# A hybrid decoder layer on eight cores: another order of dilated-attention groups, and the first output projection spread over more units

**Profile.** The page is one execution under the profiler, slowest core; times in us unless marked ns, Lnnn a source line. Parts: engine busy times, 40 slices in busy tenths (PEclk is TensorE's granted clock), DMA queues, the critical chain, the costliest instruction groups (busy, mean ns, idle before and its releaser), DMA issues.

```text
span 1725.3 us, 33555 instructions; the slowest of 8 cores (1708.4 to 1725.3 us)
## 1 busy us (share of the span) xinstructions
PE 1609.0 (93%) x10873; PEld 795.6 (46%) x11056; DVE 1096.8 (64%) x1665; ACT 805.1 (47%) x1063; POOL 664.3 (39%) x971
## 2 busy tenths in 40 slices
PE   3899998989999967999999999999999999999996
PEld 1445454555545534444444444444444444444443
DVE  0344445665666767794794794794794794794773
ACT  0355556665666845551541541542542542542450
POOL 1000000000000225375475575575565565565534
PEclk9899999999999788999999999999999999999999
DMA  9567867877685442971531531541541541531421
GB/s 143 104 139 130 165 136 174 185 153 176 161 190 126 157 147 57 261 212 46 208 125 59 197 133 50 199 144 50 196 147 50 196 135 62 195 100 64 155 74 49
DMA packets 100107, 235.08 MB, mean 136 GB/s; under 512 B 22368, under 2 KB 70624, under 8 KB 84448
## 3 DMA queue, kind: packets, MB, share of 16 engines
q1 hardware_dynamic: 72448, 199.37, 34.9%
q0 software_dynamic: 27488, 33.56, 14.5%
HBM read 228.70 MB, written 49.28 MB: 161 GB/s over the span
## 4 chain that ended last, share of the span: by engine, by line
PE 77%; DMA 8%; issue 6%; DVE 4%; POOL 3%; ACT 2%; SPq 1%; DVEq 0%; ACTq 0%; POOLq 0%
PE pall L641 29%; PE pall L662 16%; PE pall L510 6%; PE pall L608 6%; PE pall L542 5%; PE pall L557 5%; PE pall L577 4%; DMA sb_tabA<-etab 3%; PE pall L537 3%; DMA sb_wo<-w_o 2%; POOL sb_xr L967 1%; DMA sb_xb<-x_d 1%; DVE sb_pt L871 1%; DMA sb_wu<-wup_d 1%; PE pall L532 1%
## 5 line engine op out<-in xcount | busy, mean ns | idle before, releaser
L641 PE MATMUL pall<-sb_hT,sb_wu 128*128 128x512 bf16 x2746 | 618.3, 380 | 8.5 <-DMA sb_wu<-wup_d 3.1
L641 PEld LDWEIGHTS pall<-sb_hT,sb_wu 128*128 128x128 bf16 x2816 | 274.7, 98 | 333.0 <-issue 7.2
L778 ACT ACTIVATE sb_ys<-pall,sb_cst 128x512 f32<-128x512 f32 x352 | 254.2, 773 | 305.5 <-PE pall L641 283.9
L718 ACT ACTIVATE sb_pt<-pall 128x1024 bf16<-128x1024 f32 (+1 forms) x236 | 238.4, 1016 | 189.6 <-PE pall L577 187.6
L662 PE MATMUL pall<-sb_wd,sb_gT 128*128 128x512 bf16 x1383 | 303.9, 379 | 1.4
L1033 POOL TENSOR_TENSOR sb_gT<-sb_ys 128x512 bf16<-128x512 f32 x176 | 191.9, 1091 | 128.6 <-ACT sb_ys L758 128.6
L662 PEld LDWEIGHTS pall<-sb_wd,sb_gT 128*128 128x128 bf16 x1408 | 136.6, 98 | 163.9 <-issue 2.8
L916 DVE SCALAR_TENSOR_TENSOR sb_ys<-pall,sb_cst,sb_ys 128x512 f32<-128x512 f32 x176 | 131.3, 746 | 79.4 <-ACT sb_ys L778 78.5
L758 ACT ACTIVATE sb_ys<-sb_ys 128x512 f32<-128x512 f32 x176 | 110.6, 629 | 128.5 <-POOL sb_ys L1045 126.7
L967 POOL TENSOR_TENSOR sb_xr<-sb_xr,sb_gb 128x1024 f32<-128x1024 f32 x64 | 151.3, 2363 | 43.5 <-DVE sb_xr L818 43.0
L608 PE MATMUL pall<-sb_pt,sb_ones 128*64 128x128 bf16 (+1 forms) x1488 | 163.4, 277 | 0.0
(11 more groups left out here) (75 smaller groups left out, 1524.0 us busy)
## 6 DMA issues: line engine op xcount, KB each, us to landing
sb_wu<-wup_d SPq DMA_DIRECT2D x88, 1024.0 KB, 5.0
sb_xb<-x_d SPq DMA_DIRECT2D x24, 1024.0 KB, 7.8
sb_xr<-x SPq DMA_DIRECT2D x32, 512.0 KB, 6.0
y<-sb_xr SPq DMA_DIRECT2D x31, 512.0 KB, 2.7
wup_d<-w_up POOLq DMA_DIRECT2D x11, 1024.0 KB, 22.2
sb_xb<-xT POOLq DMA_DIRECT2D x8, 1024.0 KB, 16.1
x_d<-sb_xb SPq DMA_DIRECT2D x8, 1024.0 KB, 5.5
accT_d<-sb_oT SPq DMA_DIRECT2D x64, 128.0 KB, 5.8
```

The lines of the kernel that those rows point to most:

```text
L641: mm = pe.matmul(pall[:, pair_banks(u)[half], :], lhsT=wu[k % NWU][:, kc, off + half * 128:off + half * 128 + 128], rhs=hT[t % 2][:, kc, : ...
L718: act.activation(out=pt[i % NPT][:, :, lo:512], in_=pall[:, SLOT_BANK[("S", i)]:SLOT_BANK[("S", i)] + 2, lo:512], func=AF.Exp, scale=0.125 ...
L778: act.activation(out=ys[n % NY][:, half, 0:TT], in_=pall[:, pair_banks(PAIRS_T * t + i)[half], :], func=AF.Identity, scale=col(C_CW + cc * ...
```

**Old kernel.**

| | us |
|---|---|
| median of three runs | 1720.64 (1720.59 to 1725.70) |
| profiled execution: span of the slowest core | 1725.3 |
| fastest core of that execution | 1708.4 |
| TensorE busy | 1609.0 (93%) |
| VectorE busy | 1096.8 (64%) |
| ScalarE busy | 805.1 (47%) |
| GpSimd busy | 664.3 (39%) |

**Computes.**

```python
D_MODEL = 1024; BATCH = 8; SEQ = 4096; HEAD_DIM = 64; D_FF = 2816
B_PATTERNS = ((128, 1), (512, 4), (2048, 16))      # (window, dilation)

def mixer_b(qb, kb, vb):                            # 8 heads, (B,S,512) -> (B,S,512)
    for (w, r) in B_PATTERNS:
        ...                                         # banded attention over every r-th key, ALiBi
        outs.append(...); lses.append(...)
    wts = softmax(stack(lses), axis=0)
    return sum(wts[..., None] * stack(outs), axis=0)

def reference(x, w_in, norm_a_g, norm_b_g, sinks_a, w_o, ln1_g, ln1_b,
              w_up, conv_w, conv_b, w_down, ln2_g, ln2_b):
    proj = x @ w_in
    qa, ka, va, qb, kb, vb = split(proj)
    oa = rms_norm(mixer_a(qa, ka, va, sinks_a), norm_a_g)   # window of 128 keys, with sinks
    ob = rms_norm(mixer_b(qb, kb, vb), norm_b_g)
    mix = concatenate([oa, ob], axis=-1) @ w_o
    h = layer_norm(ALPHA * x + mix, ln1_g, ln1_b)
    u = causal_dwconv(h @ w_up, conv_w, conv_b)
    gate, val = u[..., :D_FF], u[..., D_FF:]
    ff = (gelu(gate) * val) @ w_down
    return layer_norm(ALPHA * h + ff, ln2_g, ln2_b)
```

**Patch.** In each pair of the second mixer, tiles 0 to 3 now come directly behind the four groups of dilation 16 that cover the first half of the sequence, and tiles 4 to 7 behind the other four. In the last pair this makes the first tile ready earlier; its squares now stand at units 15 to 20, the row sums at 21, and its eight projections at units 22 to 36, two apart, with the layer norm and the transposes every four units. The output weights are loaded through two float32 buffers in place of one, by GpSimd's queue in place of SyncE's, the first two of them ahead of the end of the query and key projections. The buffers lie over memory that is free once the first mixer has ended, which moves what lies behind them; the first two loads of up-projection weights therefore wait for the last unit of dilation 16 of the last pair and stand at unit 32.

```diff
@@ attention_units @@
         for n in range(2):
             for c in range(4):
                 group(p, "r16", n, c, (16,))
-        for t in range(NTT):
-            group(p, "b", t, 0, (1, 4))
+            for t in range(4 * n, 4 * n + 4):
+                group(p, "b", t, 0, (1, 4))
@@
 FIRST_ROWS = [(LAST_PAIR + at, kind, i) for at, kind, i in
-              [(26 + i // 2, "sq", i) for i in range(4)] + [(29, "rms", 0)] + [(30 + i, "wo", i) for i in range(8)] +
-              [(32 + 2 * s, "ln1a", s) for s in range(4)] + [(33 + 2 * s, "ln1b", s) for s in range(4)] +
-              [(36 + 2 * s, "hb", s) for s in range(4)] + [(38 + 2 * s, "tr", s) for s in range(4)]]
+              [(15, "sq", 0), (16, "sq", 1), (17, "sq", 2), (20, "sq", 3), (21, "rms", 0)] +
+              [(22 + 2 * i, "wo", i) for i in range(8)] + [(25 + 4 * s, "ln1a", s) for s in range(4)] +
+              [(26 + 4 * s, "ln1b", s) for s in range(4)] + [(28 + 4 * s, "hb", s) for s in range(4)] +
+              [(29 + 4 * s, "tr", s) for s in range(4)]]
@@ memory @@
-            wo32 = sb(ab, "wo32", [128, D], F32)
...
                 acc32 = sb(st, "acc32", [128, 2, S], F32)
+                wo32 = [sb(st, f"wo32_{i}", [128, D], F32) for i in range(2)]
...
-            live = NPT * 2048 + 8192 + 4096 + 4096 + 4096 + 4096 + 4608 + 24576 + 8192 + 8192 + 2 * VROW + 4096 + 6144
-            sb(st, "pad2", [128, live // 2 - NJ * TT - NJ * D - 2 * 4096 - 2 * 4096], BF16)
...
-        wo_in = sem("wo_in")
+        wo_in = [sem(f"wo_in{i}") for i in range(2)]
@@ vector, E of a tile @@
-                        if t == 0:
-                            dve.wait_ge(r16_act, 8 * (p - 4) + 8)
-                            dve.wait_ge(r16_dve, 8 * (p - 4) + 8)
+                        if t % 4 == 0:
+                            dve.wait_ge(r16_act, 8 * (p - 4) + t + 4)
+                            dve.wait_ge(r16_dve, 8 * (p - 4) + t + 4)
@@ gpsimd @@
+            def load_wo(kc):
+                if kc >= 2:
+                    pool.wait_ge(wo_scaled, kc - 1)
+                pool.dma_start(out=wo32[kc % 2][:], in_=w_o_v[:, kc, :]).then_inc(wo_in[kc % 2], 16)
+
+            pool.wait_ge(mask_done, NA)
+            for k in range(4):
+                pool.wait_ge(vst_out[k], 16 * NTT)
+            load_wo(0)
+            load_wo(1)
             pool.wait_ge(qk_mm, NQ)
             for kc in range(8):
-                pool.wait_ge(wo_in, 16 * (kc + 1))
-                pool.tensor_scalar(out=wo_bf[:, kc, :], in0=wo32[:], scalar1=col(C_GATT + kc), scalar2=1.0, op0=ALU.mult,
+                pool.wait_ge(wo_in[kc % 2], 16 * (kc // 2 + 1))
+                pool.tensor_scalar(out=wo_bf[:, kc, :], in0=wo32[kc % 2][:], scalar1=col(C_GATT + kc), scalar2=1.0, op0=ALU.mult,
                                    op1=ALU.mult).then_inc(wo_scaled, 1)
+                if kc + 2 < 8:
+                    load_wo(kc + 2)
@@ sync @@
-                elif kind == "S" and LAST_PAIR - 2 <= i < LAST_PAIR + 6:
-                    kc = i - LAST_PAIR + 2
-                    if kc > 0:
-                        sp.wait_ge(wo_scaled, kc)
-                    sp.dma_start(out=wo32[:], in_=w_o_v[:, kc, :]).then_inc(wo_in, 16)
+                elif kind == "S" and i == LAST_PAIR + 32:
+                    sp.wait_ge(wup_cast, 16 * 11)
+                    sp.wait_ge(pv_mm, last_unit(9) + 1)
+                    for k in range(2):
+                        load_wu(k)
...
                         for s in range(NSUB):
                             load_x(0, s)
-                        sp.wait_ge(wup_cast, 16 * 11)
-                        sp.wait_ge(pv_mm, LAST_PAIR + 12)
-                        for k in range(2):
-                            load_wu(k)
```

**After the run.** Run time stayed within half a per cent, up by 0.24%.

| | before | changed |
|---|---|---|
| median of 20 runs, us | 1722.71 | 1728.61 |
| ratio to the kernel before, with 95% interval | 1 | 1.0024 (1.0015 to 1.0033) |
| profiled execution, slowest core, us | 1725.3 | 1730.0 |

The medians take in every run, slow ones too; the ratio compares the fast runs alone. By the ratio the change made the kernel about 4 us slower (0.0024 x 1722); forecast were 11 us less.

What follows compares the result with a forecast made beforehand. TensorE was taken as nearly full before the last pair's projections, then held by their chain of matmul and VectorE additions. Saving 6 (wait) plus 7 (spreading) less 2 (ramp) gave 1720.6 - 11 = 1709 us, range 1700 to 1719.

Steps and rivals of the forecast that it cites:

- The wait for the load of attention output (`at`): Last pair: ScalarE's squares wait for `at`, landing at 612.9 us behind the weight loads; early loads remove about 6 us.
- The first 22 units of the last pair: Start of the last pair, 565 to 609 us: 22 units at 2.0 us each, taken from the stretch 560 to 600.
- 16 units with eight projections: Last pair, after the first 22 units: spread projections at 5.5 us for two units, 44 us against 51 today.
- the last units and the tail: End of the last pair: five units, 10 us, and 4 us of tail, ending at 667 us against 678.
- the whole sum of 102 us: Last pair from 565 to 667 us: 44 us, 44 us, 10 us and 4 us of tail.
- Seven us from spreading the projections: Last pair: eight projections in consecutive units cost about 4.4 us each; spreading them was to save 7 us.
- The three pairs of heads before the last stay the same: Second mixer before the last pair: no gain or loss counted; the change was placed at about 565 to 680 us.
- The strongest rival: All four pairs: dilation-4 values needed at unit 6, not 14, stall TensorE 4 x 8 us, 1741 us; slower overall 0.07.

**Why the prediction was wrong.**

**The main cause.** In the changed kernel GpSimd's eight passes over the first tile's rows (gain and offset of the first layer norm, some 2.6 us each) run beside VectorE's attention masks and in front of the transposes, and the forecast had no term for them. With these passes cut to 8 of 1024 columns the changed kernel ran at 0.9942 (0.9921 to 0.9964) of the kernel before instead of 1.0024, and the last pair of heads, which carries these rows, took 101.5 us instead of 116.8. The same cut in the kernel before saved 8.2 us of the last pair. So the passes cost 15.3 us after the change and 8.2 before it: 7 us more.

**How the passes cost time.** First, masks wait. A bf16 mask takes 0.69 us; in the changed kernel those that start during a pass take 2.2 to 2.8 us and end about 0.55 us after the pass. A mask that starts 0.23 us ahead of a pass takes its usual 0.68 us. Seven masks were lengthened by 13.8 us in all, against three by 5.2 us before. The values and sums that read a mask's output, and VectorE's next additions, stand behind it. By the Trainium skill, "SBUF — State Buffer", section "Who interferes with whom", a VectorE instruction with two SBUF inputs contends with a GpSimd instruction that reads SBUF, because its second input comes through the shared read interface. The traces agree: the mask has two SBUF inputs and waits (2.83 us), while the addition with one input in PSUM stays at 0.75 us. Second, the chain normalised rows, two passes, cast on ScalarE, transposes on TensorE had only three units of room. TensorE was idle for 12.5 us before the transposes, against 3.4 with the passes cut. With the casts and transposes three and four units later the last pair took 113.2 us, 3.6 less. Third, TensorE's granted clock: between 600 and 660 us its median over the cores was 0.84 in the changed kernel, 0.89 before and 0.94 with the passes cut. On one core it was 0.52, nearly the lower level of 1.2 GHz, from 655 to 660 us, right behind 5 us in which TensorE was busy for 1.01 us. What this part is worth by itself was not measured apart; it is contained in the 15.3 us.

**How the parts weigh.** That the passes cost 15.3 us is shown; how these divide between masks and chain is not. Later casts and transposes with full passes brought 3.6 us, left the lengthening at 13.9 us and the last pair 11.7 us above the kernel with cut passes, but ScalarE then waited 11.0 us for the transposes, so a part of the chain's cost was still in it. Extra full passes off the chain lengthened masks by 4.0 us, and the last pair took 3.7 us more. In the kernel before, 5.2 us of lengthening went with 8.2 us of time. That the masks are the larger part is the likelier reading, no more.

**Step by step.**
- *The wait for the load of attention output (`at`), 6 us, goes.* Right in kind, too large in size: in the kernel before ScalarE waited for it 4.1 us on the slowest core, 2.0 to 4.6 us on six of the eight cores and not at all on two. With the weights early and the rows at their old places the last pair took 110.9 us and no such wait was left; with the weights late, in the same new order of groups, it took 115.0. That is 4.1 us, but the kernel with late weights also waited for values of dilation 4. Against the kernel before (114.5) the gain was 3.6 us.
- *The first 22 units of the last pair at 2.0 us, 44 us.* (A unit is one set of scores with its exponential, mask and values.) They took 40.1 us, and 39.3 in the kernel before: 1.8 us a unit.
- *16 units with eight projections at 5.5 us for two, 44 us; then 14 us for the last units and the tail.* This is the step that failed. Measured were 58.0 and 18.7 us. The sum had counted TensorE's work and the round of matmul and additions, and left out what lies in order between them on VectorE, ScalarE and GpSimd. The kernel before already showed three long masks, of up to 2842 ns where the median is 683 ns. Without the passes the two stretches took 46.3 and 14.5 us. That the whole sum of 102 us nearly meets the 101.5 us measured without them is partly luck, since the first term was 5 us too high (39.3 us measured there) and these two together 3 us too low.
- *Seven us from spreading the projections, two units apart in place of one after another.* With the passes cut in both kernels, the new layout beat the old by 4.8 us (101.5 against 106.3), and the new order and early weights alone had brought 3.6. So the spreading by itself brought, as the difference of these, about 1 us even without the passes. With the passes in full it cost 5.9 us: moving the rows back to their old places brought the last pair from 116.8 to 110.9 us and the kernel to 0.9977 (0.9961 to 0.9994).
- *The three pairs of heads before the last stay the same.* They did not: the new order of groups costs the two before the last 2.5 to 4 us (184.4 against 188.4 us with the order changed alone). There TensorE waits 3.0 to 3.6 us for VectorE's copy of dilation-16 sums out of PSUM, a wait that the old order does not have. The wait was not taken away in any run, so its price is read from the traces only.
- *The strongest rival, values of dilation 4 that land too late.* It did not happen in the changed kernel: no wait for them shows, and the slowest landing was 18.3 us. It was near: with the new order and the output weights still on SyncE's queue, TensorE waited 0.7 to 3.5 us for them in the last pair, on seven of the eight cores.

So the forecast and the result, 11 us less and about 4 more, are some 15 us apart. About 7 of them are what the passes cost more than before, about 6 a gain that was put too high even without them (4.8 us instead of 11), and 2.5 the other pairs.

**What to carry to other kernels.**

Before work is moved next to other work, look up what the two engines that then run side by side read: a GpSimd pass over SBUF held up VectorE's masks with two SBUF inputs (2.83 in place of 0.69 us), and not its additions that read one input from PSUM (0.75 us). The sign in a profile is the spread of one group of equal instructions: here the longest mask had four times the median, a wait that was counted as busy. Spreading work over more units gives the engines more room only if what hangs on it, down to the last cast and transpose in each engine's order, gets as much room too; in this kernel that room was worth 3.6 of the 15.3 us that the passes cost.

**What the runs showed of the hardware.**

A mask caught by a pass is charged with the rest of that pass and 0.55 us more: 2.83 us in place of 0.69, and it is put down as busy, so VectorE looked fuller (60.71 of 80 us against 55.45) with three instructions fewer. Which of the two starts first decides: a mask that starts 0.23 us ahead of a pass takes 0.68 us. In the other direction little was seen: a pass that starts while a mask or a normalisation with two SBUF inputs is running takes 2.60 to 2.68 us, one that starts with none running 2.35 to 2.37 us.
